# Alternating the two token halves, and so the PSUM banks, within a unit of matrix products

### What does this kernel compute?

```python
hn = rms_norm(x, norm_mix)
x = x + stick_breaking_attention(hn, w_in, q_gain, k_gain, w_out)   # q, k, v = split(hn @ w_in, 3)
h = rms_norm(x, norm_ffn)
x = x + (silu(h @ w_gate) * (h @ w_up)) @ w_down                    # D_FF = 5632
gate = sigmoid(rms_norm(x, ple_norm) @ ple_w_gate)
x = x + gate * (p @ ple_w_proj)
```

### What was edited?

Within a unit the two token halves now alternate from matmul to matmul, so that consecutive products write different PSUM tiles. A tile's last unit keeps the old order, first half and then second half. In a tile's first unit the waits for both halves of the accumulator pair stand ahead of all its products.

```diff
             def products(U, u, parts, blocks, pair, start, stop, before):
+                def term(tb, i, c, n):
+                    a, w = TERMS[n]
+                    return pe.matmul(acc[pair][tb][:, :], parts[a][:, c, tb * P:(tb + 1) * P],
+                                     w_parts[w][:, slot(u), i, :],
+                                     start=(start and i == 0 and n == 0),
+                                     stop=(stop and i == len(blocks) - 1 and n == 2))
+
                 pe.wait_ge(lo_ready, U + 1)
                 for tb in range(TB):
                     if start:
                         pe.wait_ge(acc_free[pair][tb], before)
+                if stop:
+                    for tb in range(TB):
+                        for i, c in enumerate(blocks):
+                            for n in range(3):
+                                last = term(tb, i, c, n)
+                        last.then_inc(unit_used if tb == TB - 1 else half_done, 1)
+                else:
                     for i, c in enumerate(blocks):
-                        for n, (a, w) in enumerate(TERMS):
-                            last = pe.matmul(acc[pair][tb][:, :], parts[a][:, c, tb * P:(tb + 1) * P],
-                                             w_parts[w][:, slot(u), i, :],
-                                             start=(start and i == 0 and n == 0),
-                                             stop=(stop and i == len(blocks) - 1 and n == 2))
-                    if tb == TB - 1:
-                        last.then_inc(unit_used, 1)
-                    elif stop:
-                        last.then_inc(half_done, 1)
+                        for n in range(3):
+                            for tb in range(TB):
+                                last = term(tb, i, c, n)
+                    last.then_inc(unit_used, 1)
```

### What does the profiler show before the change?

How to read it: one execution, slowest core, us unless ns; L and a number is a source line. 1 busy time by engine, 2 the same in 40 slices (tenths; PEclk the granted TensorE clock), 3 DMA queues, 4 the chain that set the end, 5 groups by cost and what they waited for, 6 DMA issues and landing times.

```text
span 1254.4 us, 17289 instructions
## 1 busy us (share of the span) xinstructions
PE 1246.2 (99%) x5688; PEld 1029.1 (82%) x5688; DVE 702.5 (56%) x778; ACT 623.3 (50%) x752; POOL 78.2 (6%) x126
## 2 busy tenths in 40 slices
PE   8999999999999999999999999999999999999998
PEld 7888888888888888888888888888888788888886
DVE  6667576675665555555555455555545454545554
ACT  5458486675854544444444444444434343434443
POOL 0312103021000200000000000000000000002000
PEclk9999999999999999999999999999999999999999
DMA  7655555555556666666666666666565646564664
GB/s 261 202 172 163 154 182 166 168 158 161 164 167 187 176 195 183 199 185 189 191 188 185 195 189 184 181 201 186 165 206 162 204 162 206 161 206 160 193 217 134
DMA packets 120462, 229.24 MB, mean 183 GB/s; under 512 B 7490, under 2 KB 9844, under 8 KB 120436
## 3 DMA queue, kind: packets, MB, share of 16 engines
q1 hardware_dynamic: 119252, 226.80, 58.8%
q10 hardware_dynamic: 1184, 2.11, 0.4%
HBM read 226.78 MB, written 2.10 MB: 182 GB/s over the span
## 4 chain that ended last, share of the span: by engine, by line
PE 98%; DVE 0%; issue 0%; ACT 0%; DMA 0%; SPq 0%; ACTq 0%; DVEq 0%
PE acc L895 93%; PE T L909 2%; PE T L923 1%; PE Z L923 1%; PE R L946 1%; DMA x<-in_x 0%; ACT w_hi L381 0%; PE acc L1007 0%; PE Z L936 0%; DVE w_lo L613 0%; PE R L947 0%; DVE stage L859 0%; DVE x L862 0%; DVE neg_log_1m L666 0%; ACT softplus L440 0%
## 5 line engine op out<-in xcount | busy, mean ns | idle before, releaser
L613 DVE TENSOR_TENSOR w_lo<-raw,w_hi 128x1024 fp32r<-128x1024 f32 (+1 forms) x448 | 528.7, 1189 | 421.5 <-ACT w_hi L381 420.6
L381 ACT ACTIVATE w_hi<-raw 128x1024 fp32r<-128x1024 f32 (+1 forms) x448 | 455.4, 1021 | 556.3 <-PE acc L895 537.1
L895 PE MATMUL acc<-w_hi,xT_hi 128*128 128x512 f32 x1216 | 477.5, 393 | 0.0
L895 PE MATMUL acc<-w_hi,xT_lo 128*128 128x512 f32 x1216 | 473.7, 390 | 0.0
L895 PE MATMUL acc<-w_lo,xT_hi 128*128 128x512 f32 x1216 | 473.2, 389 | 0.0
L895 PEld LDWEIGHTS acc<-w_hi,xT_lo 128*128 128x128 f32 x1216 | 228.2, 188 | 48.0
L895 PEld LDWEIGHTS acc<-w_lo,xT_hi 128*128 128x128 f32 x1216 | 228.5, 188 | 46.0
L895 PEld LDWEIGHTS acc<-w_hi,xT_hi 128*128 128x128 f32 x1216 | 228.4, 188 | 45.8
L895 PE MATMUL acc<-w_hi,hT_hi 128*128 128x512 f32 x352 | 140.0, 398 | 0.1
L895 PE MATMUL acc<-w_hi,hT_lo 128*128 128x512 f32 x352 | 139.5, 396 | 0.0
L895 PE MATMUL acc<-w_lo,hT_hi 128*128 128x512 f32 x352 | 139.5, 396 | 0.0
(11 more groups left out here) (121 smaller groups left out, 654.9 us busy)
## 6 DMA issues: line engine op xcount, KB each, us to landing
raw<-in_sb_w_in SPq DMA_DIRECT2D x96, 512.0 KB, 3.8
raw<-in_ffn_w_gate SPq DMA_DIRECT2D x88, 512.0 KB, 3.8
raw<-in_ffn_w_up SPq DMA_DIRECT2D x88, 512.0 KB, 3.7
raw<-in_ffn_w_down SPq DMA_DIRECT2D x80, 512.0 KB, 4.2
raw<-in_sb_w_out SPq DMA_DIRECT2D x32, 512.0 KB, 4.6
raw<-in_ple_w_gate SPq DMA_DIRECT2D x20, 512.0 KB, 4.8
raw<-in_ple_w_gate SPq DMA_DIRECT2D x24, 256.0 KB, 3.4
raw<-in_ffn_w_down SPq DMA_DIRECT2D x16, 256.0 KB, 3.1
```

Source lines behind the costliest of these rows:

```text
L381: act.activation(w_parts[0][:, slot(u), 0:n, :], raw[:, slot(u), 0:n, :], ACT.Copy).then_inc(hi_ready, 1)
L613: dve.tensor_tensor(w_parts[1][:, slot(u), 0:n, :], raw[:, slot(u), 0:n, :], w_parts[0][:, slot(u), 0:n, :].bitcast(F32), ALU.subtract).th ...
L895: last = pe.matmul(acc[pair][tb][:, :], parts[a][:, c, tb * P:(tb + 1) * P], w_parts[w][:, slot(u), i, :], start=(start and i == 0 and n = ...
```

### What were the times without the change?

| what | value |
|---|---|
| median time, range of 3 runs | 1257.43 us, 1257.14 to 1258.39 |
| span of the profiled execution | 1254.4 us |
| TensorE matmul busy | 1246.2 us (99%) |
| TensorE weight load busy (overlaps) | 1029.1 us (82%) |
| VectorE busy | 702.5 us (56%) |
| ScalarE busy | 623.3 us (50%) |
| chain that ended last | TensorE 98% |
| mean granted TensorE clock | 0.999 |
| HBM traffic over the span | 182 GB/s |

### What was expected?

The prediction took TensorE, busy 1246.2 of 1254.4 us, to set the end. Bank alternation counted 0 and boundary waits 6 x 1.05 + 4 x 0.96 = 10.1 us, giving 1267.5 us, range 1260 to 1272.

### Faster or slower?

Slower: a run takes 0.97% more time than it did.

The changed kernel takes 1269.18 us (median of 4 runs, 1268.28 to 1270.71); beside it the kernel before took 1257.29 us. The ratio is 1.0097, 95% interval 1.0085 to 1.0110: slower by 11.9 us. The span of the profiled execution grew from 1254.4 to 1266.6 us, by 12.2 us, at the same mean granted clock of 0.999.

The account below looks back on a forecast made before the run.

Parts of the forecast that it names:

- The cause forecast: At a tile's first unit, TensorE waits for both accumulator halves before its first matmul; 10.1 us lost in all.
- Alternating banks: Between matmuls within a unit, a change of PSUM bank gains and costs nothing the rows resolve; counted as 0.
- The rival named in the prediction: Alternating banks shortens each of some 5,000 products by 5 ns, returning 25 us, ending near 1242 us; faster 0.10.
- the six: Two ends of output-projection tiles, three between down-projection tiles, one before the embedding's gate: 1.05 us lost at each.
- a value one: End of each of four value tiles: TensorE waits for the second half's drain, 0.96 us each.
- the restart: TensorE's start after a VectorE release, taken as 0.05 us and included in each boundary's wait.
- 10.1 us: Sum of the waits at tile boundaries: 6 x 1.05 + 4 x 0.96, with no TensorE slack to return it.

### Why was the prediction right, and what it sized too small?

**The cause forecast is the cause.** The main cause of the 11.9 us is that a tile's first unit waits for both accumulator halves before its first product, while VectorE is still draining the second half of the tile before. With that wait alone moved, and the products in their old order, the kernel took 1268.49 us, against 1269.18 us of the full change; with the tile's first unit put back and the other units still alternating, it took 1256.61 us, against 1256.77 us of the kernel before beside it.

**Alternating banks was counted as 0, and is 0.** The prediction took it from rows of one unit, where the product that changes bank starts as far behind its predecessor as any other. From the first to the last up tile there are 1920 products, seven eighths of them in units that alternate after the change, and 80 transposes; the kernel before took 898.11 - 453.78 = 444.33 us for them and the changed one 903.67 - 459.33 = 444.34 us. The rival named in the prediction, that 5 ns come back for each of some 5,000 products (about 4,500 alternate), fell with that. The Trainium skill, "TensorE: Matmul & The Clock Gate", section "A second HAM failure mode: psum-queue depth-cycling", tells of a kernel that cycled through PSUM banks, idled between groups of matmuls and had its clock oscillate; here the granted clock stayed at 0.999 with the banks alternating, so this trace does not show that.

**The boundaries were found, ten of them, each sized too small.** A boundary here is a place where a tile follows another at once on the same pair of accumulators. The waits of TensorE show exactly six behind line 770, VectorE's drain of the output- and down-projection tiles, and four behind line 657, its drain of the value tiles. The prediction gave 1.05 us to each of the six and 0.96 us to a value one; two of the three between down-projection tiles set the timeline back by 1.21 and 1.23 us, the first three value ones by 1.11, 1.09 and 1.11 us. The term that was too small is the restart. It was taken as 0.05 us from another release by VectorE. In the changed kernel the drain at a down-projection boundary ends at 968.48 and the next weight load starts at 968.60, 0.12 us later, the matmul at 968.63. From that first product to the third it takes 0.55 us, where two products in full flow take 0.47 us. That is 0.10 + 0.08 us more than the sum had; the same delays, within 0.02 us, stand at all ten boundaries. A smaller error went the other way. The prediction took 1.05 us from a down-projection boundary for all six, but at the two ends of output-projection tiles and before the embedding's gate the drain ends earlier: at the first of these, in the kernel before, the next tile began at 387.14 and the drain took from 387.34 for 0.69 us, which with the same 0.05 us gives 0.94 us. These three measured 1.11 to 1.12 us.

**An eleventh boundary was left out.** The prediction counted no wait between one embedding-gate tile and the next. Between them stands one unit of two blocks, the embedding's projection, while ScalarE drains the gate's accumulators. The trace of the changed kernel shows one place where that unit wasn't enough:

```profile
1185.02 1.06 ACT L381 ACTIVATE w_hi<-raw 128x1024 fp32r<-128x1024 f32 x1 [2.77 <-DMA raw<-in_ple_w_gate]
...
1185.98 1.25 ACT L578 ACTIVATE stage<-acc,rstd 128x512 f32<-128x512 f32 x2
...
1187.38 0.69 PE L891 MATMUL acc<-w_hi,xT_hi 128*128 128x512 f32 x2 [0.84 <-ACT stage L578]
```

ScalarE comes to the drain, line 578, only after converting a unit of weights, and that waited 2.77 us for its DMA. The drain of both halves ends at 1185.98 + 1.25 = 1187.23, and TensorE, which now needs both, starts at 1187.38. The shift against the kernel before grows from 10.50 us ahead of this wait to 11.51 us behind it. This one depends on when the DMA lands: with only the wait moved, ScalarE waited 1.12 us for the DMA at this place, and TensorE didn't wait; a wait of 0.2 us for line 578 came one tile later.

**The sum by the trace.** From before the first of the ten boundaries to behind the tenth the shift goes from -0.68 us to 10.50 us, by 11.2 us, where the prediction had 10.1 us. Two other stops are in this figure. Between the fourth value tile and the next mark the shift grows by only 0.71 us, since a stop of TensorE for the attention's `weight` (a wait of 0.17 us) that stood behind this boundary before is gone, which gives 0.38 us back. A stop for VectorE's low part of the weights inside a down-projection tile adds 0.13 us; it adds 0.15 us with the tile's first unit put back too, so the moved wait isn't needed for it. The eleventh boundary adds 1.0 us. The last 0.6 us come in later in the embedding, nearly all at one place where TensorE waits 0.71 us for VectorE's low part of the weights, as against 0.19 us before. With the tile's first unit put back, 0.25 us came in at that place; what moved that wait was not tested. Together these are 12.8 us; with the 0.7 us by which this execution was ahead at its start, for a reason that was not tested, 12.1 us are left, close to the 12.2 us by which the span grew.

**The wait is a matter of distance.** With three products of the first half ahead of the second half's wait, the kernel took 1260.52 us, 0.34 us for each value boundary in place of 1.10 us. With the six products that the old order has there, nothing was left of it: with the tile's first unit put back, the shift stayed between 0.40 and 0.45 us over the same three value boundaries. The Trainium skill, "PSUM — Partial Sum Buffer", section "Engine vs sequencer instructions", says that matmuls start and complete in program order. The trace is in line with it, as no product went ahead of the wait before it: at the down-projection boundary the first half had been free since VectorE's drain of it, which began at 966.41 and took 0.69 us, yet its first product started at 968.63, behind the wait for the other half.

### What carries over to other kernels?

Where an accumulator of two halves is drained half by half, the order of the next tile's products decides how much of the drain is hidden: keep one half's products ahead of the wait for the other half in the tile's first unit. (The tile's last unit finished one half before the other in every kernel here, so what that order is worth was not tested.) A reordering can so change nothing in the bulk of the products, and still cost time at the few places where a wait had stood between the reordered parts. Count the boundaries at which the same buffer is written again at once, and price each from the end of the drain to the second matmul that follows, not to the first.

### What did the runs show of the hardware?

Consecutive matmuls that write two PSUM banks in turn are spaced as those that stay in one: from the first to the last up tile 444.34 against 444.33 us, for 1920 products of 128x512, seven eighths of them in units that alternate, and 80 transposes.

A stop of TensorE for a drain costs more than the time to the drain's end. At all ten boundaries of the changed kernel the first matmul started 0.15 us after VectorE's drain ended, and the second started 0.31 us after the first, where products in full flow are 0.23 us apart: 0.23 us in all. Where three products of one half ran ahead and only the other half's wait stood before the next product, that one started 0.05 us after the drain's end (964.61 - 964.56), and the one behind it 0.34 us later: 0.16 us in all. Why the first takes longer was not tested.
